# Decayed retention scores as one double-width operand, and the samples' state read turned round

## The diff under test

The u step of heads 1 to 3 uses `wide` in place of `three`: the high and low parts of the decayed scores lie in one tile `S_hl` and go as one moving operand of 384 columns. VectorE then reads two halves of the bank for the low part of u. The samples' state read of each head comes out transposed (state and values are the weights, 4 columns move) into the place where the transposes of step `t4` put it, so the copy by ScalarE and the transposes go; VectorE adds it to the sum directly. The mean of the last head comes before the output steps of the head before, and their order changes with it. ScalarE loads the table of the Silu in step `t2`. The 14 filling matmuls ahead of the last output are gone.

```diff
--- before.py
+++ after.py
@@ -62,11 +62,8 @@
         if h:
             steps.append(("scores", h))
         if h == 1:
-            steps.append(("t3", 0))
-        steps.append(("q", h + 1, 0))
-        if h:
-            steps.append(("t4", h - 1))
-        steps.append(("q", h + 1, 1))
+            steps += [("t3", 0), ("t4", 0)]
+        steps += [("q", h + 1, 0), ("q", h + 1, 1)]
         if h:
             steps.append(("mean", h - 1))
         steps.append(("k", h + 1, 0))
@@ -77,13 +74,13 @@
             steps += [("out", h - 1, i) for i in range(KT // 2)]
         steps += [("u", h, 0), ("u", h, 1), ("o", h)]
         if h:
-            steps += [("gate", h, 0), ("t2", h), ("gate", h, 1), ("gate", h, 2), ("t3", h), ("gate", h, 3)]
+            steps += [("gate", h, 0), ("t2", h), ("gate", h, 1), ("gate", h, 2), ("t3", h), ("t4", h), ("gate", h, 3)]
         else:
             steps += [("gate", h, 3), ("t2", h)]
     h = RH - 1
-    steps += [("t4", h - 1), ("scores", h), ("gate", h, 0), ("mean", h - 1), ("u", h, 0), ("gated", h - 1), ("var", h - 1), ("u", h, 1), ("t1", h), ("mix", h - 1), ("o", h)]
-    steps += [("gate", h, 1), ("t2", h), ("gate", h, 2), ("gate", h, 3), ("t3", h), ("out", h - 1, 0), ("t4", h), ("out", h - 1, 1)]
-    steps += [("mean", h), ("gated", h), ("out", h - 1, 2), ("var", h), ("mix", h), ("out", h - 1, 3)]
+    steps += [("scores", h), ("gate", h, 0), ("mean", h - 1), ("u", h, 0), ("gated", h - 1), ("var", h - 1), ("u", h, 1), ("t1", h), ("mix", h - 1), ("o", h)]
+    steps += [("gate", h, 1), ("t2", h), ("gate", h, 2), ("gate", h, 3), ("t3", h), ("t4", h), ("mean", h), ("out", h - 1, 0)]
+    steps += [("gated", h), ("var", h), ("out", h - 1, 1), ("out", h - 1, 2), ("mix", h), ("out", h - 1, 3)]
     return steps + [("out", h, i) for i in range(KT // 2)]
 
 
@@ -139,7 +136,7 @@
 NG = G_SINK + UNITS
 
 
-N_WARM, WARM_MIX, WARM_QUERIES, WARM_PAIR, WARM_NEXT, WARM_TURN, WARM_OUT = 70, 14, 9, 3, 2, 5, 6
+N_WARM, WARM_QUERIES, WARM_PAIR, WARM_NEXT, WARM_TURN, WARM_OUT = 70, 9, 3, 2, 5, 6
 BANK_SMALL = 4
 Q_BANKS, QT_BANK = (6, 7), 5
 
@@ -233,9 +230,9 @@
         S_f = place("S_f", [JT, NQ + P])
         mix_last = place("mix_last", [2, ET, NL], F32R)
         at[0] -= 4 * 2 * ET * NL
-        S_hi = place("S_hi", [JT, NQ + P], F32R)
-        lo_at = at[0]
-        S_lo = place("S_lo", [JT, NQ + P], F32R)
+        lo_at = at[0] + 4 * JT * (NQ + P)
+        S_hl = place("S_hl", [2, JT, NQ + P], F32R)
+        S_hi, S_lo = S_hl[:, 0, :, :], S_hl[:, 1, :, :]
         u_at = at[0]
         x_raw = place("x_raw", [KT, NX - NL])
         u_hl = place("u_hl", [2, KT, NL + P], F32R, u_at)
@@ -247,7 +244,7 @@
         s0_at = at[0]
         s0 = place("s0", [2, 2, DV])
         v_stk, k_s, k_stk = place("v_stk", [DV], F32R), place("k_s", [DK + STK]), place("k_stk", [DK + STK], F32R)
-        os_tok = place("os_tok", [DV])
+        u_rest = place("u_rest", [2, NQ])
         vs_rep, k_rep, qd = place("vs_rep", [ET, STK]), place("k_rep", [2, STK]), place("qd", [2, STK])
         x_loc = place("x_loc", [KT, NL])
         rstd_bc = place("rstd_bc", [NX])
@@ -328,7 +325,7 @@
         gate_b, gate_read, gate_pre, gate_act = sem("gate_b"), sem("gate_read"), sem("gate_pre"), sem("gate_act")
         pst_done, pst_out = sem("pst_done"), sem("pst_out")
         t1_mm, t1_done, t2_mm, v_hi_done, t2_done = sem("t1_mm"), sem("t1_done"), sem("t2_mm"), sem("v_hi_done"), sem("t2_done")
-        os_mm, os_copied, t4_mm, os_done = sem("os_mm"), sem("os_copied"), sem("t4_mm"), sem("os_done")
+        os_mm, os_done = sem("os_mm"), sem("os_done")
         upd_mm, s_new, s_out = sem("upd_mm"), sem("s_new"), [sem("s_out0"), sem("s_out1")]
         osum_done, mean_mm, centred, osq_done, sqsum_done = sem("osum_done"), sem("mean_mm"), sem("centred"), sem("osq_done"), sem("sqsum_done")
         var_mm, var_sqrt, mixed, mix_hi_done, mix_lo_done = sem("var_mm"), sem("var_sqrt"), sem("mixed"), sem("mix_hi_done"), sem("mix_lo_done")
@@ -742,9 +739,7 @@
                         prompt_state()
                 elif kind == "t2":
                     sample_values(h)
-                elif kind == "t3":
-                    act.wait_ge(os_mm, h + 1)
-                    copy(os_tok[0:TD, :], ps[0:TD, 1, :]).then_inc(os_copied, 1)
+                    S.activation(table_warm, eps, ACT.Silu)
                 elif kind == "mean":
                     act.wait_ge(gate_pre, ET * (h + 1))
                     gate = gate_of(h)
@@ -999,7 +994,6 @@
 
             def keys(h, x):
                 if h >= 2:
-                    pe.wait_ge(os_copied, h - 1)
                     pe.wait_ge(s_new, h - 1)
                 c = AT["k", h, x]
                 chunk_ready(c)
@@ -1014,11 +1008,6 @@
                         pe.matmul(ps[:, 1, KA * x:KA * x + KA], w[wi], xg[:, xi, k, 0:KA], start=first, stop=end)
                         last = pe.matmul(ps[:, 2 + x, 0:KB], w[wi], xg[:, xi, k, KA:NX], start=first, stop=end)
                 last.then_inc(used, 1)
-
-            def filler(bank, n):
-
-                for _ in range(n):
-                    pe.matmul(ps[:, bank, 0:2 * P], xg[:, 0, 0, 0:P], xg[:, 0, 0, 0:2 * P], start=True, stop=True)
 
             def input_norm():
 
@@ -1065,7 +1054,11 @@
                 for d in range(KT // 2 * half, KT // 2 * half + KT // 2):
                     bank, at = ring_bank(), slice(P * d, P * d + P)
                     for t in range(JT):
-                        last = three(ps[:, bank, 0:width], (xr_hi[:, t, at], xr_lo[:, t, at]), (S_hi[:, t, 0:width], S_lo[:, t, 0:width]), t == 0, t == JT - 1)
+                        w = xr_hi[:, t, at], xr_lo[:, t, at]
+                        if h == 0:
+                            last = three(ps[:, bank, 0:width], w, (S_hi[:, t, 0:width], S_lo[:, t, 0:width]), t == 0, t == JT - 1)
+                        else:
+                            last = wide(halves(bank, NQ), w, S_hl[:, :, t, 0:NQ], t == 0, t == JT - 1)
                     last.then_inc(u_mm, 1)
 
             def values(h):
@@ -1100,26 +1093,22 @@
 
             def sample_rows(h):
 
+                pe.wait_ge(t1_done, h + 1)
                 pe.wait_ge(t2_done, h + 1)
                 pe.wait_ge(s0_in[h % 2], 16 * (h // 2 + 1))
+                for e in range(ET):
+                    rows, out = slice(P * e, P * e + P), ps[:, BANK_SMALL, T4_AT + TD * e:T4_AT + TD * e + TD]
+                    for x in range(2):
+                        pe.matmul(out, s0[:, h % 2, x, rows], qd[:, x, 0:TD], start=(x == 0), stop=False)
+                    last = pe.matmul(out, v_stk[0:STK, rows], k_stk[0:STK, DK:DK + TD], start=False, stop=True)
+                last.then_inc(os_mm, 1)
                 if h + 1 < RH:
                     pe.wait_ge(rope_mul, 2 * (h + 2))
                 else:
                     pe.wait_ge(s_new, h)
-                pe.matmul(ps[0:STK, 1, :], k_stk[0:STK, DK:DK + STK], v_stk[0:STK, :], start=True, stop=False)
-                for x in range(2):
-                    last = pe.matmul(ps[0:STK, 1, :], qd[:, x, :], s0[:, h % 2, x, :], start=False, stop=(x == 1))
-                last.then_inc(os_mm, 1)
                 for x in range(2):
                     last = pe.matmul(ps[:, 2 + x, :], k_stk[0:STK, P * x:P * x + P], v_stk[0:STK, :], start=True, stop=True)
                 last.then_inc(upd_mm, 1)
-
-            def sample_outputs(h):
-                pe.wait_ge(os_copied, h + 1)
-                pe.wait_ge(t1_done, h + 1)
-                for e in range(ET):
-                    last = pe.transpose(ps[:, BANK_SMALL, T4_AT + TD * e:T4_AT + TD * e + TD], os_tok[0:TD, P * e:P * e + P], ident[0:TD, 0:TD])
-                last.then_inc(t4_mm, 1)
 
             def column_mean(h, at, done, tiles):
 
@@ -1138,8 +1127,6 @@
 
             def out(h, i):
                 c = AT["out", h, i]
-                if h == RH - 1 and i == 0:
-                    filler(0, WARM_MIX)
                 chunk_ready(c)
                 for m in range(2):
                     bank = ring_bank()
@@ -1160,12 +1147,12 @@
                 pe.matmul(ps[:, BANK_SMALL, 0:NL], ones, sq_acc[:, :], start=True, stop=True).then_inc(stat_mm, 1)
 
             do = {"q": queries, "k": keys, "gate": gate, "scores": scores, "t1": sample_scores, "u": weighted, "o": values,
-                  "t2": sample_values, "t3": sample_rows, "t4": sample_outputs, "mean": mean, "var": variance, "out": out, "norm": input_norm}
+                  "t2": sample_values, "t3": sample_rows, "mean": mean, "var": variance, "out": out, "norm": input_norm}
             pe.wait_ge(ones_set, 1)
             for _ in range(N_WARM):
                 pe.matmul(ps[:, 1, 0:2 * P], S_hi[:, 0, 0:P], S_hi[:, 0, 0:2 * P], start=True, stop=True)
             for step in STEPS:
-                if step[0] not in ("gated", "mix"):
+                if step[0] not in ("t4", "gated", "mix"):
                     do[step[0]](*step[1:])
 
 
@@ -1587,7 +1574,13 @@
```

(13 more changed lines are left out.)

## What the kernel has to compute

```python
def step(s, inp):
    qc, kc, vc = inp
    scores = jnp.einsum('bihd,bjhd->bhij', qc, kc) * dmask[None]
    inner = jnp.einsum('bhij,bjhe->bihe', scores, vc)
    cross = jnp.einsum('bihd,bhde->bihe', qc, s) * q_dec
    s_new = s * c_dec + jnp.einsum('bjhd,bjhe->bhde', kc * k_dec, vc)
    return s_new, inner + cross
...
mu = jnp.mean(o, axis=-1, keepdims=True)
var = jnp.mean(jnp.square(o - mu), axis=-1, keepdims=True)
o = ((o - mu) * lax.rsqrt(var + EPS)).reshape(B, L, dv).astype(x.dtype)
return (jax.nn.silu(gate) * o) @ w_out, s_fin
```

## The kernel as it stood

| | |
|---|---|
| measured times | 616.64 and 678.18 us (median 647.41) |
| the profiled execution | 616.63 us |
| its span on the slowest core | 614.9 us (all cores 610.9 to 614.9) |
| TensorE matmul busy | 587.9 us (96%) |
| weight load busy (overlaps matmul) | 522.9 us (85%) |
| VectorE busy | 450.1 us (73%) |
| ScalarE busy | 356.1 us (58%) |
| GpSimd busy | 126.0 us (20%) |
| chain that ended last | TensorE 69%, DMA 11%, VectorE 8%, issue 5%, ScalarE 5% |

### Profiler output for the unedited kernel

The page is one execution under the profiler, slowest core; times in us unless marked ns, Lnnn a source line. Parts: engine busy times, 40 slices in busy tenths (PEclk is TensorE's granted clock), DMA queues, the critical chain, the costliest instruction groups (busy, mean ns, idle before and its releaser), DMA issues.

```text
span 614.9 us, 11887 instructions; the slowest of 8 cores (610.9 to 614.9 us)
## 1 busy us (share of the span) xinstructions
PE 587.9 (96%) x3911; PEld 522.9 (85%) x3911; DVE 450.1 (73%) x668; ACT 356.1 (58%) x568; POOL 126.0 (20%) x139
## 2 busy tenths in 40 slices
PE   8989999999999998999899999999999898999986
PEld 8989998999999988999799999999996665565553
DVE  4788457678757765778789877757668667988785
ACT  5563235435543446666477766655565677877773
POOL 0143032202240231013435545420110100000000
PEclk9989999999999999999899999999999999999999
DMA  7793053544455251463999977737619646999993
GB/s 225 255 320 121 35 173 119 190 137 139 137 197 171 91 185 70 137 206 103 297 335 345 298 228 227 232 108 246 226 43 292 232 140 213 308 350 337 310 335 113
DMA packets 35411, 126.52 MB, mean 206 GB/s; under 512 B 4233, under 2 KB 4510, under 8 KB 35352
## 3 DMA queue, kind: packets, MB, share of 16 engines
q1 hardware_dynamic: 33120, 118.56, 59.2%
q0 software_dynamic: 1936, 6.90, 3.2%
q10 hardware_dynamic: 296, 0.30, 0.2%
HBM read 122.97 MB, written 3.03 MB: 205 GB/s over the span
## 4 chain that ended last, share of the span: by engine, by line
PE 69%; DMA 11%; DVE 8%; issue 5%; ACT 5%; POOL 1%; SPq 1%; DVEq 0%; ACTq 0%; POOLq 0%
PE ps L976 22%; PE ps L977 11%; PE ps L969 7%; PE ps L971 6%; PE ps L970 6%; DMA raw<-in_w 5%; PE ps L978 3%; PE ps L1015 3%; PE ps L1014 3%; DMA w_raw<-in_wr 3%; DVE w_lo L1444 2%; DMA row_raw<-in_xrow 2%; DMA w_raw<-in_w 2%; ACT w_hi L611 2%; PE ps L1333 1%
## 5 line engine op out<-in xcount | busy, mean ns | idle before, releaser
L1444 DVE TENSOR_TENSOR w_lo<-w_raw,w_hi 128x1024 fp32r<-128x1024 f32 x82 | 103.5, 1267 | 27.1 <-ACT w_hi L611 26.8
L611 ACT ACTIVATE w_hi<-w_raw 128x1024 fp32r<-128x1024 f32 x83 | 87.3, 1054 | 35.2 <-PE ps L978 10.6
L1444 DVE TENSOR_TENSOR lo<-raw,hi 128x1024 fp32r<-128x1024 f32 x63 | 75.9, 1220 | 11.6 <-ACT hi L611 11.2
L611 ACT ACTIVATE hi<-raw 128x1024 fp32r<-128x1024 f32 x63 | 65.6, 1053 | 8.9 <-DMA raw<-in_w 7.9
L976 PE MATMUL ps<-x2g,hi 128*128 128x392 f32 x182 | 54.6, 362 | 1.7 <-DVE lo L1444 1.5
L1444 DVE TENSOR_TENSOR w_lo<-raw,w_hi 128x1024 fp32r<-128x1024 f32 x38 | 45.9, 1222 | 7.0 <-ACT w_hi L611 6.6
L977 PE MATMUL ps<-x2g,lo 128*128 128x196 f32 x208 | 48.8, 255 | 0.0
L611 ACT ACTIVATE w_hi<-raw 128x1024 fp32r<-128x1024 f32 x38 | 39.3, 1053 | 5.2 <-DMA raw<-in_w 4.4
L976 PE MATMUL ps<-x2g,w_hi 128*128 128x392 f32 x126 | 39.6, 374 | 1.4 <-DVE x2g L1448 0.8
L977 PEld LDWEIGHTS ps<-x2g,lo 128*128 128x128 f32 x208 | 39.3, 190 | 0.0
L969 PE MATMUL ps<-S_hi,xr_hi 128*128 128x192 f32 (+1 forms) x128 | 36.6, 286 | 1.8 <-DVE u_hl L1448 1.3
(11 more groups left out here) (378 smaller groups left out, 1772.3 us busy)
## 6 DMA issues: line engine op xcount, KB each, us to landing
raw<-in_w SPq DMA_DIRECT2D x105, 512.0 KB, 7.5
w_raw<-in_wr SPq DMA_DIRECT2D x64, 512.0 KB, 4.4
w_raw<-in_w SPq DMA_DIRECT2D x47, 512.0 KB, 6.6
row_raw<-in_xrow SPq DMA_DIRECT2D x4, 512.0 KB, 10.1
s<-in_state POOLq DMA_DIRECT2D x4, 512.0 KB, 5.4
out_st_s<-s POOLq DMA_DIRECT2D x4, 512.0 KB, 5.2
dec<-in_dec POOLq DMA_DIRECT2D x4, 384.0 KB, 4.5
x_raw<-in_xk SPq DMA_DIRECT2D x4, 320.0 KB, 10.6
```

Source lines behind the costliest of these rows:

```text
L611: copy = lambda out, src, **kw: S.activation(out, src, ACT.Copy, **kw)
L1444: tt = lambda out, a, b, op: V.tensor_tensor(out, a, b, op)
```

## Expected

The prediction took TensorE, by the spacing of its matmuls, to bound the kernel where the change acts. From 616.6 us: minus 4 (score product), plus 0.5 (VectorE), minus 2 (last head) gave 611 us, between 606 and 616.

## On the chip

Run time went up by 0.98%.

The changed kernel is slower: the ratio to the kernel before is 1.0098, with a 95% interval of 1.0066 to 1.0130, so about 622.7 us where the kernel before takes 616.6. Its lowest time is 621.62 us (before: 615.94). The medians of all executions (635.44 and 630.92 us) hold executions in which the cores of a die ran at a lower clock; the ratio leaves those out.

A forecast was written before the change was run, and what follows sets the result against it.

The forecast's parts named there:

- the scaling of the last head would start 2 us sooner: End of the retention: the last head's sum reaches the mean at once, so the scaling at 279.77 starts perhaps 2 us sooner.
- VectorE's order takes the rest of its lead: Last head: the copy at 269.94 comes near 266, but VectorE's order leaves only perhaps 2 us for the scaling.
- no gain on heads 0 to 2: Transposed state read: 16 weight loads and short matmuls, about 2 us against 1.72; later transposes go; no gain on these heads.
- VectorE's lag: Score product, heads 1 to 3: VectorE falls 1 to 2 us behind per head, just covered; 0.5 us taken back in all.
- the term of 4 us less 0.5: Score product, heads 1 to 3: 0.045 us saved times 96 is 4 us, less 0.5 us for VectorE's second readings.
- The way to a slower kernel that was named: VectorE's 24 more readings hold banks and splits; without filling matmuls TensorE idles before the last output, its clock falls: about 621 us.

## Afterwards

### Why the prediction was wrong

The forecast was a gain of 5.6 us, from 616.6 to 611; the kernel became 1.0% slower, about 6 us.

**The main cause is one weight split, which the new end of the retention put behind the last mean.** The forecast said that with the last mean pulled ahead of the output steps the scaling of the last head would start 2 us sooner. The sum did reach the mean early: the copy that feeds it stands 2.4 us behind the start of the state read, where it stood 6.5 us behind. But every engine goes through the list of steps in order. With the mean, ScalarE's wait for the centred sums, its square and its table load moved ahead of the weight split for the next output step, and VectorE idled 3.8 us for that split. Its output readings came late, and TensorE stood twice with no free bank, 1.8 us and then 1.0 us on four cores and 2.6 on the others; on all 8 cores the clock fell to half close behind one of these waits. The scaling started 3.3 us later than before, counted from the start of the state read. The stage from the transposes of the last head's values to the last output went from 22.95 to 27.71 us. With that one split moved ahead of the mean on both engines, and everything else as in the change, the stage took 23.14 us and the kernel 1.0007 of the time before (0.9988 to 1.0026), where the changed kernel took 1.0098 (1.0066 to 1.0130): the loss of 1% was gone. Even so the scaling started 0.9 us sooner than in the kernel before, not 2. The forecast said "VectorE's order takes the rest of its lead" and never followed ScalarE's list.

The split is not the only thing that the forecast had wrong. Added one after the other to the kernel before, the three parts measure so: the wide score product 0.25% slower (about 1.5 us; forecast: 3.5 us gained), the transposed state read a further 0.5% (3.2 us; forecast: nothing), the new end as it was built a further 0.2% (1.3 us, not clear of noise; forecast: 2 us gained). With the split moved the new end is worth 0.7% (1.0077 with the old order of the last steps and the 14 filling matmuls put back, 1.0007 with this end), which makes up for the other two. No run kept the new end and undid the state read alone, so what that would give back is open.

**The state read lost by the clock what it saved in work.** The samples' state read was turned round: state and values are the weights, and 4 columns move in place of 512. The forecast took it for 2 us in place of 1.72 and for no gain on heads 0 to 2. Its length was about right: 20 short matmuls in 2.15 us (262.46 to 264.61). The 1.72 us of the old read leaves out its first matmul and is a length on the chain; from its start to the start of the update it was 1.54 us. What was left out is that the granted clock falls to half in it or behind it: at 21 of 32 reads, 4.9 us of lost clock per core (one minus the granted clock, summed over the time), where no read of the kernel before is followed by a fall. In one and the same execution the stage with the read of head 0, from the transposes of its values to its mean, takes 11.7 us on the cores without a fall, 13.3 on cores with one and 14.9 on the core where the clock stays low twice as long; before the change it took 12.4. For head 1 these are 18.06, 19.63 and 21.25 us, and 19.65 before. So without a fall the read was a gain, and one fall costs such a stage 1.6 us. With the old read in place, and only the score product changed, the falls were gone; the new read added to that, with the old end, cost 0.5%. What keeps the clock is not settled: among the wide matmuls of a gate tile the same short matmuls left it at full speed on 22 of 24 reads, among matmuls of 196 columns on 4 of 8, and eight matmuls of 256 columns within each read, whose result nobody reads, did not stop the falls on the first two heads.

The Trainium skill, "TensorE: Matmul & The Clock Gate", "Part 1: The HAM clock gate", says that a monitor of TensorE's activity gates the clock between 1.2 and 2.4 GHz. The two levels agree with this trace (0.50 and 1.00 of full speed). A table of that page, "Why this matters for your kernels", advises against idle gaps of TensorE, to keep the fast clock; here the clock fell with TensorE busy 2.00 of 2.00 us. The same page, "LDWEIGHTS (loading the stationary operand)", puts the load of a weight tile at its columns divided by 1.2 GHz, which gives an estimate of 0.107 us for 128 columns; the trace agrees where the clock is at 1.00, with 0.1075 us per short matmul (2.15 us for 20).

**The score product was right on two heads and wrong on the third.** It became a pair of matmuls in place of a triple, with a second reading of each tile by VectorE. The pair did cost 0.29 us in place of 0.34 for the triple, and the stages with u of heads 1 and 2 became 1.2 and 1.0 us shorter when the product was made wide alone; VectorE's lag stayed covered there, as forecast. On the last head it did not. ScalarE comes to the first tile of u only behind two table loads and the square of a mean, so TensorE, sooner done with three banks, waited there 2.4 us in place of 1.3. Between the two halves of u VectorE has the product with the gate and the reciprocal of the head before; with 0.84 us per tile in place of 0.42 it came late for the last tile too, a further wait of 1.5 us. The stage with u of head 3 grew by 1.7 us (by 1.2 on the one core whose clock did not fall in it) and the one behind it by 0.5. So the term of 4 us less 0.5 was mis-sized: the wide product alone made the kernel 0.25% slower (0.06% to 0.44%).

**The way to a slower kernel that was named** was 621 us, by banks and splits held up by VectorE and by a fall of the clock before the last output once the filling matmuls were gone. Both halves happened, and the number came near: 622.7. But VectorE was itself held up, by ScalarE's part of the split, and the missing filling matmuls alone did not bring the fall: with the split moved the kernel runs without them, and no fall begins between 271 and 300 us on any core.

### What to carry to other kernels

When a step is pulled forward in a list that all engines share, follow each engine's share of it: what else stands behind it in that engine's order, and who needs that next. A step that waits (here a mean with a table load) should not stand ahead of a split or a copy that another engine needs sooner. And price a rewrite of a few matmuls by the granted clock behind them as well as by their own length: here a run of 20 short matmuls, which kept TensorE busy, was followed by half the clock for the full-size ones in 21 of 32 cases.

### What the runs showed of the hardware

The granted clock fell to half in stretches in which TensorE was busy without a gap, in or behind runs of 20 matmuls of 4 moving columns each; 512-column matmuls doing the same read were not followed by a fall in 64 reads of two kernels. It also fell on all 8 cores around two waits of TensorE, of 1.8 us and of 1.0 or 2.6 us, and on none where a single wait of 0.7 us was left of them. Whether a fall comes differs from core to core in one execution (head 0: 4 cores of 8), so the cores drift apart, and the slowest one sets the time: spans of 612.3 to 624.6 us against 610.9 to 614.9 before.
